# Cutting the per-head preparation of a gated DeltaNet mixer into smaller scheduling steps

### Which function is being tuned?

```python
qkv = jax.nn.silu(_conv_rows(qkv, p['dn_conv_w'], n_rows))     # 3 taps along the tokens, rows of 64
q = _l2norm(qkv[0]) * (DN_HEAD_DIM ** -0.5)
k = _l2norm(qkv[1])
v = qkv[2]
...
o_f, s_f = _gated_delta_chunked(q, k, v, g[0], beta[0], s0_f)  # per head: solve in chunks, then a scan
o_b, s_b = _gated_delta_chunked(flip(q), flip(k), flip(v), ...)
o = _rmsnorm_head(o_f + flip(o_b)) * jax.nn.silu(z)
```

### What does the change do?

`head_prep` yields about 28 times instead of 5: after each projection, each instruction of the convolution (the four small row-edge corrections stay together), each activation and each normalising or transposing step. k, q and v go through one loop. A new generator `conv_g` stands for `conv` here; `conv` stays for the other branch of the mixer. The projection is now copied from PSUM to `scr[0]` by ACT (one more ACT instruction for each of k, q and v), the convolution reads that copy and writes `scr[1]`, and SiLU works in place on `scr[1]`. The arithmetic on the other engines is the same.

```diff
+            def conv_g(src, srck, dst, dstk, wc):
+                w0, w1, w2 = (PT[:, c:c + 1] for c in wc)
+                act(lambda e: e.activation(out=dst[:], in_=src[:, 0:T], func=AF.Identity, scale=w1), srck + ["PT"], dstk)
+                yield
+                dve(lambda e: e.scalar_tensor_tensor(out=dst[:, 1:T], in0=src[:, 0:T - 1], scalar=w0, in1=dst[:, 1:T], op0=ALU.mult, op1=ALU.add),
+                    srck + ["PT"] + dstk, dstk)
+                yield
+                dve(lambda e: e.scalar_tensor_tensor(out=dst[:, 0:T - 1], in0=src[:, 1:T], scalar=w2, in1=dst[:, 0:T - 1], op0=ALU.mult, op1=ALU.add),
+                    srck + ["PT"] + dstk, dstk)
+                yield
...
+                yield
             def head_prep(h):
...
-                for m in (1, 0):
+                s0k, s1k = [("scr", 0)], [("scr", 1)]
+                for m in (1, 0, 2):
                     psQ, kQ = ps_pair()
                     proj(psQ, wv[:, m], (0, 128), kQ, rk)
+                    act(lambda e, psQ=psQ: e.activation(out=scr[0][:], in_=psQ[:], func=AF.Identity), kQ, s0k)
+                    yield
                     wc = [136 + tap * 24 + m * 8 + h for tap in range(3)]
-                    conv(psQ, kQ, scr[0], [("scr", 0)], wc)
-                    act(lambda e: e.activation(out=scr[1][:], in_=scr[0][:], func=AF.Silu), [("scr", 0)], [("scr", 1)])
...
+                    yield from conv_g(scr[0], s0k, scr[1], s1k, wc)
+                    act(lambda e: e.activation(out=scr[1][:], in_=scr[1][:], func=AF.Silu), s1k, s1k)
                     yield
+                    if m < 2:
+                        act(lambda e: e.activation(out=scrb[0][:], in_=scr[1][:], func=AF.Square), s1k, [("scrb", 0)])
+                        psN, kN = ps_pair()
...
+                        pe(f, [("scrb", 0), "cb"], kN)
+                        act(lambda e, psN=psN: e.activation(out=scr[0][:], in_=psN[:], func=AF.Ln, bias=epsc[:, 0:1]), kN + ["epsc"], s0k)
+                        yield
+                        act(lambda e: e.activation(out=scr[0][:], in_=scr[0][:], func=AF.Exp, scale=-0.5), s0k, s0k)
+                        yield
                     if m == 1:
...
+                        dve(lambda e: e.tensor_tensor(out=scr[1][:], in0=scr[1][:], in1=scr[0][:], op=ALU.mult), s0k + s1k, s1k)
+                        yield
...
+                    if m >= 1:
                         psT_, kT_ = ps_pair()
...
```

More of the change, by code:

```diff
@@ L628, in mixer @@
             bm16, nmk16, nmk32 = cb[:, 768:896], cb[:, 896:1024], cb[:, 1024:1152]
+            def conv_g(src, srck, dst, dstk, wc):
[8 more added lines that the diff above has]
+                yield
+                dve(lambda e: e.scalar_tensor_tensor(out=tf, in0=src[:, 63:1023:64], scalar=w0, in1=Fb, op0=ALU.mult, op1=ALU.mult),
+                    srck + ["PT", "Fb"], ["tf"])
+                dve(lambda e: e.tensor_tensor(out=dst[:, 64:1024:64], in0=dst[:, 64:1024:64], in1=tf, op=ALU.subtract), dstk + ["tf"], dstk)
+                dve(lambda e: e.scalar_tensor_tensor(out=tf, in0=src[:, 64:1024:64], scalar=w2, in1=Fb, op0=ALU.mult, op1=ALU.mult),
+                    srck + ["PT", "Fb"], ["tf"])
+                dve(lambda e: e.tensor_tensor(out=dst[:, 63:1023:64], in0=dst[:, 63:1023:64], in1=tf, op=ALU.subtract), dstk + ["tf"], dstk)
+                yield
             def head_prep(h):
@@ L634, in head_prep @@
                 wv = r[:, 0:4096].rearrange("p (m c n) -> p m c n", m=4, c=8)
-                for m in (1, 0):
+                s0k, s1k = [("scr", 0)], [("scr", 1)]
+                for m in (1, 0, 2):
                     psQ, kQ = ps_pair()
                     proj(psQ, wv[:, m], (0, 128), kQ, rk)
+                    act(lambda e, psQ=psQ: e.activation(out=scr[0][:], in_=psQ[:], func=AF.Identity), kQ, s0k)
+                    yield
                     wc = [136 + tap * 24 + m * 8 + h for tap in range(3)]
-                    conv(psQ, kQ, scr[0], [("scr", 0)], wc)
-                    act(lambda e: e.activation(out=scr[1][:], in_=scr[0][:], func=AF.Silu), [("scr", 0)], [("scr", 1)])
[L641 to L649, removed]
-                    yield
@@ new lines, in head_prep, with f @@
+                    yield from conv_g(scr[0], s0k, scr[1], s1k, wc)
+                    act(lambda e: e.activation(out=scr[1][:], in_=scr[1][:], func=AF.Silu), s1k, s1k)
+                    yield
+                    if m < 2:
+                        act(lambda e: e.activation(out=scrb[0][:], in_=scr[1][:], func=AF.Square), s1k, [("scrb", 0)])
+                        psN, kN = ps_pair()
+                        def f(e, psN=psN):
+                            e.matmul(psN[:, 0:512], lhsT=onesb, rhs=scrb[0][:, 0:512], start=True, stop=True)
+                            return e.matmul(psN[:, 512:1024], lhsT=onesb, rhs=scrb[0][:, 512:1024], start=True, stop=True)
+                        pe(f, [("scrb", 0), "cb"], kN)
[3 more added lines that the diff above has]
+                        yield
@@ L651, in head_prep @@
                     if m == 1:
-                        dve(lambda e: e.tensor_tensor(out=scr[1][:], in0=scr[1][:], in1=scr[0][:], op=ALU.mult), [("scr", 0), ("scr", 1)], [("scr", 1)])
+                        dve(lambda e: e.tensor_tensor(out=scr[1][:], in0=scr[1][:], in1=scr[0][:], op=ALU.mult), s0k + s1k, s1k)
+                        yield
                         act(lambda e: e.activation(out=qkT[:, :, 0, :], in_=scr[1][:].rearrange("p (t n) -> p t n", t=8), func=AF.Identity),
-                            [("scr", 1)], [K("kT", hp)])
+                            s1k, [K("kT", hp)])
@@ L655, in head_prep @@
+                        yield
+                    elif m == 0:
+                        dve(lambda e: e.scalar_tensor_tensor(out=qkT[:, :, 1, :], in0=scr[1][:].rearrange("p (t n) -> p t n", t=8), scalar=128.0 ** -0.5,
+                                                             in1=scr[0][:].rearrange("p (t n) -> p t n", t=8), op0=ALU.mult, op1=ALU.mult),
+                            s0k + s1k, [K("qT", hp)])
+                        yield
+                    if m >= 1:
                         psT_, kT_ = ps_pair()
@@ L661, in f @@
                             return last
[L662 to L691, removed]
+                        pe(f, s1k + ["cf"], kT_)
+                        dst_ = ktok if m == 1 else vtok
+                        dve(lambda e, psT_=psT_, dst_=dst_: e.tensor_copy(out=dst_.rearrange("p t n -> p (t n)"), in_=psT_[:]), kT_,
+                            [K("ktok" if m == 1 else "vtok", hp)])
+                        yield
                 psQ, kQ = ps_pair()
```

### What did one profiled run look like?

One profiled execution on the slowest core, in us unless ns is written; L12 is line 12 of the kernel. 1 busy time (PEld: TensorE's weight loads), 2 busy tenths in 40 slices (PEclk: granted clock), 3 DMA queues, 4 the chain that ended last, 5 costly groups with the idle time before them and its releaser, 6 DMA issues.

```text
span 2477.0 us, 30905 instructions; the slowest of 8 cores (2460.9 to 2477.0 us)
## 1 busy us (share of the span) xinstructions
PE 1566.5 (63%) x10618; PEld 880.0 (36%) x10618; DVE 1006.2 (41%) x1699; ACT 749.1 (30%) x938; POOL 732.2 (30%) x1046
## 2 busy tenths in 40 slices
PE   2799933455555554653664654556555866979995
PEld 2244411233342342441441441444422322424443
DVE  3211123345564564564464464565640233331113
ACT  1411023444434434433333433433310111131102
POOL 6553330023230230230131131122313244445420
PEclk7799966687766876876766776776756988989998
DMA  9876871101010020020020010000127346546661
GB/s 182 88 78 59 84 91 17 17 2 18 4 20 5 4 22 3 4 23 2 6 23 1 7 22 1 6 5 6 23 38 108 34 52 85 64 51 73 70 59 68
DMA packets 192359, 94.37 MB, mean 38 GB/s; under 512 B 95440, under 2 KB 190032, under 8 KB 192208
## 3 DMA queue, kind: packets, MB, share of 16 engines
q0 software_dynamic: 180128, 79.58, 29.1%
q1 hardware_dynamic: 12080, 12.83, 1.6%
HBM read 163.49 MB, written 8.39 MB: 69 GB/s over the span
## 4 chain that ended last, share of the span: by engine, by line
PE 55%; DVE 15%; ACT 13%; issue 9%; DMA 4%; POOL 2%; DVEq 1%; SPq 0%; ACTq 0%; POOLq 0%
PE ps L459 12%; PE ps L507 12%; PE ps L478 6%; ACT t_arena L811 2%; POOL t_ring L201 2%; DMA t_ring<-ada_w 2%; PE ps L804 1%; DMA t_ring<-w_in 1%; PE ps L806 1%; DVE t_scr L520 1%; DVE t_scr L522 1%; PE ps L886 1%; PE ps L1088 1%; ACT t_scr L519 1%; PE ps L1070 1%
## 5 line engine op out<-in xcount | busy, mean ns | idle before, releaser
L775 POOL TENSOR_TENSOR t_arena<-t_arena,t_cb 128x512 bf16<-128x512 bf16 x64 | 88.6, 1385 | 976.9 <-ACT t_arena L770 338.7
L507 PE MATMUL ps<-t_uT,t_ring 128*128 128x512 bf16 x1152 | 321.2, 445 | 68.7 <-DMA t_ring<-w_in 67.7
L459 PE MATMUL ps<-t_uT,t_ring 128*128 128x512 bf16 x1408 | 308.8, 383 | 31.2 <-ACT t_uT L438 31.2
L507 PEld LDWEIGHTS ps<-t_uT,t_ring 128*128 128x128 bf16 x1152 | 127.0, 112 | 250.1 <-issue 157.6
L459 PEld LDWEIGHTS ps<-t_uT,t_ring 128*128 128x128 bf16 x1408 | 138.7, 99 | 201.3 <-issue 38.4
L201 POOL DMA_DIRECT2D t_ring<-w_in x193 | 117.2, 685 | 254.7 <-PE ps L507 108.5
L886 PE MATMUL ps<-t_arena 128*128 128x64 bf16 x256 | 51.9, 203 | 191.9 <-ACT t_arena L894 74.6
L466 DVE TENSOR_TENSOR t_arena<-t_scrb,ps 128x1024 bf16<-128x1024 bf16 x44 | 53.7, 1221 | 260.8 <-PE ps L459 260.8
L813 DVE CAST t_arena<-ps 128x1024 bf16<-128x1024 f32 x96 | 117.6, 1225 | 95.8 <-PE ps L806 86.0
L478 PE MATMUL ps<-t_arena,t_ring 128*128 128x512 bf16 x704 | 152.3, 379 | 3.2 <-DVE t_arena L466 3.2
L811 ACT ACTIVATE t_arena<-ps 128x1024 bf16<-128x1024 f32 x96 | 98.2, 1023 | 156.9 <-PE ps L806 114.5
(11 more groups left out here) (244 smaller groups left out, 3587.0 us busy)
## 6 DMA issues: line engine op xcount, KB each, us to landing
t_ring<-ada_w POOLq DMA_DIRECT2D x144, 128.0 KB, 7.6
t_ring<-w_in POOLq DMA_DIRECT2D x96, 128.0 KB, 5.3
t_ring<-ffn_w_gate POOLq DMA_DIRECT2D x176, 64.0 KB, 2.9
t_ring<-ffn_w_up POOLq DMA_DIRECT2D x176, 64.0 KB, 3.6
t_ring<-ffn_w_down POOLq DMA_DIRECT2D x48, 192.0 KB, 5.0
t_ring<-w_in POOLq DMA_DIRECT2D x97, 64.0 KB, 2.9
t_arena<-x SPq DMA_DIRECT2D x8, 512.0 KB, 14.6
y<-t_scr SPq DMA_DIRECT2D x8, 512.0 KB, 2.7
```

The costliest lines, as they stand in the source:

```text
L459: last = e.matmul(ps[:, half * 512:(half + 1) * 512], lhsT=v[:, m, c, fi * 128:(fi + 1) * 128], rhs=uT[:, c, half * 512:(half + 1) * 512], ...
L507: last = e.matmul(ps[:, half * 512:(half + 1) * 512], lhsT=wv[:, c, cols[0]:cols[1]], rhs=uT[:, c, half * 512:(half + 1) * 512], start=(c ...
L775: S.op("pool", lambda e, bi=bi, nm_=nm_: e.tensor_tensor(out=CC[:, bi, 0], in0=XY[:, 0], in1=bc(nm_), op=ALU.mult), [kXY, "cb"], [kGT])
```

### What were the times without the change?

| | before |
|---|---|
| time, median of 3 runs | 2479.0 us (lowest 2478.38) |
| profiled execution: its own time | 2478.58 us |
| profiled execution: span of its slowest core, shown below | 2477.0 us |
| busy share of the span: PE, PEld, DVE, ACT, POOL | 63%, 36%, 41%, 30%, 30% |
| mean granted TensorE clock, all cores | 0.781 to 0.785 |
| chain that ended last, by engine | PE 55%, DVE 15%, ACT 13%, issue 9%, DMA 4% |

### Did it help?

New time over old: 0.9438, so faster.

The changed kernel took 2341.86 us in the median against 2479.8 us; the ratio is 0.9438, with a 95% interval of 0.9426 to 0.9451. In some executions the cores of one die show a lower clock and the time is some per cent longer: ratios leave those out, and where the profiled execution was touched by it a core of the other die is shown. The profiled execution's slowest core has a span of 2343.2 us, 133.8 us less than before.

A forecast was written before the change was run, and what follows sets the result against it. Queue order, not a full engine, was taken to bound the heads' stage: of 48 us exposed a head 35 stay, so 13 us saved for each of seven heads, about 90 us, gives 2390 us, between 2310 and 2450 us.

The forecast's parts named there:

- What bounds the stage: queue order, not a full engine.: Heads' stage: no engine full, time set by queue order; five blocks of head preparation expose about 48 us a head.
- The number of rounds does not grow: Heads' stage: some 29 steps of preparation fit in the 35 rounds of a scan, so no rounds are added.
- I estimate that 35 of the 48 us stay, so 13 us are saved for each of the seven heads: Heads with preparation beside other work: 13 us saved for each of seven, about 90 us in all.
- the projections, put down as wholly exposed: Head preparation: each projection stays one block on PE, so 108.4 us for five heads, 21.7 us a head, stay exposed.
- All the rest of the preparation: Exposed time besides projections: part of the normalisation, of the transposes, and of three added copies, about 1.1 us each.
- The added copies, about 1.1 us each.: Head preparation: three added copies, about 1.1 us each by ACT's pass over the same PSUM tile, stay partly exposed.
- The first head's preparation runs alone and gains nothing.: First head: its preparation runs alone, so the saving of 13 us counts for the seven other heads only.
- The other side: Heads' stage: 28 steps stretch rounds fully, plus copies and table switching; some 8 us more a head, about 2535 us; slower: 0.07.

### Why the prediction came out as it did

The main cause of the 5.6% is the finer interleaving itself: with the changed kernel's instructions but the old five yields a steady head took 184.4 us, with all yields 157.5, against 179.6 before. The copy out of PSUM brings nothing by itself; it costs 4.6 us a head. With projection and convolution in one block again, out of PSUM, without the copy, and all later yields kept, the kernel took 2406.82 us and a steady head 167.1 us: the cuts behind the convolution bring 13.5 us a head, those before and inside it another 8.9, with the copy's cost taken off. The way to the number was right, and its size was not: 138 us were saved where 90 were forecast, so 2341.86 us lies in the lower part of the range.

- *What bounds the stage: queue order, not a full engine.* Right. Before, a steady head took 179.6 us with no engine busy for over 56% of it; the same tasks without a preparation beside them took 132.2 us. The estimate that the preparation exposes 48 us a head, taken from comparing the same six rounds with and without a preparation among them, is confirmed by 47.4.
- *The number of rounds does not grow, since some 29 steps fit beside a scan of 35 rounds.* The trace fits it. The preparation's last step (the SiLU of z) starts at 1041.74 us, before the scan beside it is done (head output at 1054.43), and the stretch without preparation took 132.6 us, against 132.2 before.
- *"I estimate that 35 of the 48 us stay, so 13 us are saved for each of the seven heads": the term that was mis-sized.* 25.0 us stay and 22.4 are saved. The part that was off is the projections, put down as wholly exposed, 21.7 us a head. They took 18.9 us in the changed kernel, and cutting seven eighths of them, 16.5 us of PE time, shortened a head by 6.6 us. At the same time the granted clock fell from 0.73 to 0.68 and the other matmuls took 4.1 us a head longer, so between 6.6 and about 10.7 of the 16.5 us were exposed, and the rest of a projection ran beside the work of the other tasks. All the rest of the preparation was put at 13 us. With only an eighth of the projections left 150.9 - 132.6 = 18.3 us a head still stay; without the slower matmuls that would be down to 14.2 us, an eighth of the projections included. So this part was about right or too small, and it did not cause the miss. How it divides between normalisation, transposes and the three copies is open.
- *The added copies, about 1.1 us each.* The right size for the instruction (1.02 us), but a part of the cost was missed. With the old yields, copies and the convolution out of SBUF together cost 4.6 us a head, of which the three copies' own length is 3.1.
- *The first head's preparation runs alone and gains nothing.* Right: it took 4 us longer (and began 2 us later). Two heads in the filling of the pipeline gained 33.0 us and five steady ones 110.2, where the sum had 7 x 13.
- *The other side, every step stretching its round by its whole length, with more switching of ACT's tables.* It did not occur: the six rounds from a head's output to the next head's first squaring step, which took 76.4 us, take 33.6; without any preparation among them they took 28.1 before the change. The heads' tasks have 48 table loads of 1.28 us in both kernels.

### What carries over to other kernels?

When several tasks are emitted into queues that run in order, the length of the serial chain between two switching points is what the other tasks wait for, even where no engine is busy for over 56% of the time. Compare a stretch with the task to the same stretch without it: the difference (47.4 us a head here) bounds what cutting it finer can bring as long as the rest of the stage stays as it is, and about half of it came back. Here the projection was also copied out of its rotating PSUM pair before the switch. The copy cost a sixth of what the yields brought (4.6 of 27.0 us); whether the yields bring as much without it, no run shows.

### What did the runs show of the hardware?

The queues kept strict order. Before the change, ACT's exponentials of a group (L743) had their input from DVE's L742 by 962.07 us, and needed nothing from the preparation. They still started only behind its normalisation, though ACT stood idle for 1.23 us in between:

```profile
964.06 1.28 ACT L648 ACT_TABLE_LOAD   x1 [1.23 <-PE ps L646]
...
967.52 1.13 ACT L743 ACTIVATE t_arena<-t_arena 128x512 f32<-128x512 f32 x2
```

The Trainium skill says so in "PSUM — Partial Sum Buffer", section "Engine vs sequencer instructions": the queues of ScalarE, VectorE and GpSimd are strictly first in, first out. The trace agrees with it, also by DVE's wait of 95.7 us before the convolutions and ACT's of 74.0 us before SiLU, which are 0.0 and 0.3 us when the same instructions are only emitted in another order.

Not expected was that the convolution's DVE instructions became slower out of SBUF. Out of PSUM every one of the 24 took 1.28 us; out of the copy the shortest took 1.27 and the longest 2.03, and with the old yields the means were 1.41 and 1.48 us. With the finer yields behind a convolution out of PSUM they stayed at 1.28 us. One of the long ones, in DVE's timeline after, with the group's bf16 multiplications a little behind it:

```profile
921.22 2.03 DVE L633 SCALAR_TENSOR_TENSOR t_scr<-t_scr,t_PT 128x1023 f32<-128x1023 f32 x1
...
925.48 1.37 DVE L778 TENSOR_TENSOR t_arena<-t_arena,t_cb 128x512 bf16<-128x512 bf16 x1
```

and POOL's timeline at the same time:

```profile
921.02 1.15 POOL L782 TENSOR_TENSOR t_arena<-t_arena,t_cb 128x512 bf16<-128x512 bf16 x1
922.13 2.13 POOL L781 TENSOR_TENSOR t_arena<-t_arena,t_cb 128x512 bf16<-128x512 bf16 x1
924.40 2.17 POOL L782 TENSOR_TENSOR t_arena<-t_arena,t_cb 128x512 bf16<-128x512 bf16 x1
```

Both engines are stretched where they overlap: POOL's 1.15 us become 2.13, and the multiplication that takes 0.41 us at its shortest in the kernel before takes 1.37. The latter is not new: in the kernel before this multiplication also took up to 1.37 us. But it is now the common case. In the five steady heads the 40 multiplications of the group (L778 and L779, before L772 and L773) took 32.0 us before and 53.6 us after, most of DVE's 29.1 us of added busy time. With the copy and the old yields they took 31.9 us, and with the later yields and no copy 50.6 us, so this comes from the new order and not from the copy. The Trainium skill's "SBUF — State Buffer", section "SBUF: two separate sides", says that a DVE instruction with two SBUF inputs and a GpSimd instruction that reads SBUF exclude each other for their whole length. The durations fit that, and the copy is what gave the convolution its second SBUF input; no run took POOL's work away to show it alone.

The third is the clock: taking about 19 us of matmuls a head out of the kernel before shortened it by 11.6 us only, while the granted clock of the stretch fell from 0.72 to 0.66 and the matmuls that were left took 4.6 us a head longer. Both clocks are averages over stretches in which the engine changed between its two levels, 1.2 and 2.4 GHz; the last 48.8 us before the last head's output, with PE busy for 30.81 of them, show a granted clock of 0.50.
